# Moving the products, attention outputs and latent queries by 32 bytes in SBUF

**Profiler page.** One profiled execution on the slowest core, in us unless ns is written; L12 is line 12 of the kernel. 1 busy time (PEld: TensorE's weight loads), 2 busy tenths in 40 slices (PEclk: granted clock), 3 DMA queues, 4 the chain that ended last, 5 costly groups with the idle time before them and its releaser, 6 DMA issues.

```text
span 888.6 us, 19378 instructions
## 1 busy us (share of the span) xinstructions
PE 869.6 (98%) x7342; PEld 842.3 (95%) x7342; DVE 702.3 (79%) x1109; ACT 475.4 (54%) x746; POOL 92.4 (10%) x136
## 2 busy tenths in 40 slices
PE   8999999999999999999999999999998999999996
PEld 7888899999999999999999999888998999999996
DVE  4798856899999779888887787888887998766542
ACT  4746565556664558344444566556545754444451
POOL 1031102000001320000011104000010200000000
PEclk8999999999999999999999999999999999999998
DMA  7453337466668985788888857755577468556651
GB/s 265 142 166 117 112 108 278 147 192 220 218 219 266 340 296 168 238 287 288 288 283 301 301 190 261 230 178 189 200 268 264 142 194 281 189 190 191 212 164 48
DMA packets 53335, 191.73 MB, mean 216 GB/s; under 512 B 5920, under 2 KB 6432, under 8 KB 53152
## 3 DMA queue, kind: packets, MB, share of 16 engines
q1 hardware_dynamic: 41760, 149.96, 50.9%
q0 software_dynamic: 10656, 39.33, 13.1%
q10 hardware_dynamic: 864, 1.67, 0.6%
HBM read 189.89 MB, written 1.05 MB: 215 GB/s over the span
## 4 chain that ended last, share of the span: by engine, by line
PE 88%; DVE 7%; issue 1%; ACT 1%; DMA 1%; SPq 0%; POOL 0%; DVEq 0%; ACTq 0%
PE ps L394 26%; PE ps L395 26%; PE ps L396 26%; DVE w_lo L1280 2%; DVE ada_raw L1571 1%; PE ps L468 1%; PE ps L470 1%; PE ps L469 1%; PE ps L590 1%; PE ps L533 1%; DMA raw<-w 1%; PE ps L564 1%; PE ps L401 1%; PE ps L485 0%; PE ps L550 0%
## 5 line engine op out<-in xcount | busy, mean ns | idle before, releaser
L1280 DVE TENSOR_TENSOR w_lo<-raw,w_hi 128x1024 fp32r<-128x1024 f32 x282 | 342.3, 1231 | 95.0 <-ACT w_hi L880 94.5
L394 PE MATMUL ps<-xh,w_hi 128*128 128x256 f32 x1296 | 363.2, 280 | 4.2 <-DVE w_lo L1280 4.2
L395 PE MATMUL ps<-xl,w_hi 128*128 128x256 f32 x1296 | 359.2, 277 | 0.0
L396 PE MATMUL ps<-xh,w_lo 128*128 128x256 f32 x1296 | 359.0, 277 | 0.0
L880 ACT ACTIVATE w_hi<-raw 128x1024 fp32r<-128x1024 f32 x282 | 288.5, 1052 | 49.1 <-PE ps L396 31.7
L394 PEld LDWEIGHTS ps<-xh,w_hi 128*128 128x128 f32 x1296 | 244.6, 189 | 8.1 <-issue 6.4
L395 PEld LDWEIGHTS ps<-xl,w_hi 128*128 128x128 f32 x1296 | 244.0, 188 | 0.6 <-issue 0.5
L396 PEld LDWEIGHTS ps<-xh,w_lo 128*128 128x128 f32 x1296 | 243.8, 188 | 0.0
L394 PE MATMUL ps<-act_hi,w_hi 128*128 128x256 f32 x528 | 148.4, 281 | 0.1
L395 PE MATMUL ps<-act_lo,w_hi 128*128 128x256 f32 x528 | 148.3, 281 | 0.0
L396 PE MATMUL ps<-act_hi,w_lo 128*128 128x256 f32 x528 | 148.3, 281 | 0.0
(11 more groups left out here) (261 smaller groups left out, 1148.0 us busy)
## 6 DMA issues: line engine op xcount, KB each, us to landing
raw<-w SPq DMA_DIRECT2D x282, 512.0 KB, 4.3
ada_raw<-ada_w POOLq DMA_DIRECT2D x72, 512.0 KB, 4.7
X<-x_in SPq DMA_DIRECT2D x4, 256.0 KB, 5.7
bm<-bias_in POOLq DMA_DIRECT2D x1, 1024.0 KB, 8.0
out<-X SPq DMA_DIRECT2D x4, 256.0 KB, 2.4
tab<-tab_in ACTq DMA_DIRECT2D x1, 640.0 KB, 4.2
gmask<-gmask_in ACTq DMA_DIRECT2D x1, 512.0 KB, 5.1
cact<-c_in POOLq DMA_DIRECT2D x1, 512.0 KB, 5.5
```

Of the source, the lines that this page charges most:

```text
L394: pe.matmul(o, lh, rh, start=start, stop=False, skip_group_check=True)
L395: pe.matmul(o, lh, rl, start=False, stop=False, skip_group_check=True)
L396: return pe.matmul(o, ll, rh, start=False, stop=stop, skip_group_check=True)
L1280: v.tensor_tensor(w_lo[:, slot(h), :], raw[:, slot(h), :], w_hi[:, slot(h), :].bitcast(F32), ALU.subtract).then_inc(lo_ready, 1)
```

**Starting point.**

- time, median of 3 runs: 891.87 us (890.37 to 892.1)
- the profiled execution: time, span: 890.41 us, 888.6 us
- TensorE matmul, busy: 869.6 us, 98% of the span, 7342 instructions
- VectorE, busy: 702.3 us, 79%
- ScalarE, busy: 475.4 us, 54%
- chain that ended last: TensorE 88%, VectorE 7%
- granted TensorE clock, mean: 0.991
- HBM: 215 GB/s over the span

**Task.**

```python
# first block: block attention over 8 heads and gated linear attention, then a convolved SwiGLU
proj = rms_norm(x, attn_norm_g) @ w_in
x = x + concat([y_moba, y_gla]) @ w_out
h = causal_dwconv(rms_norm(x, ffn_norm_g) @ w_ffn_up, conv_w, conv_b)
x = x + (silu(h_gate) * h_val) @ w_ffn_down          # the products: 256 x 2816
x = rms_norm(x, final_norm_g)

# second block: SwiGLU, latent attention and chunked attention merged, SwiGLU, all modulated by c
ada = silu(c) @ w_ada + b_ada
x = x + 0.5 * g1 * swiglu(modulate(rmsnorm(x), sh1, sc1), ffn1_w_in, ffn1_w_out)
z = modulate(rmsnorm(x), sh2, sc2) @ w_in
q, kv = rmsnorm(q_lat) @ w_uq, rmsnorm(kv_lat) @ w_ukv   # the latent queries
merged = sigmoid(gate_a) * (mla @ w_branch_a) + sigmoid(gate_b) * (chunked @ w_branch_b)
x = x + g2 * (merged @ w_out)
x = x + 0.5 * g3 * swiglu(modulate(rmsnorm(x), sh3, sc3), ffn2_w_in, ffn2_w_out)
return rmsnorm(x, final_norm)
```

**Modification.** Three paddings change. `on_line` goes from 76 to 70 elements, which puts everything behind it 32 bytes lower: the products, the attention outputs and the latent queries from 96 to 64 modulo 256 bytes, and the attention's other tiles, the tables and the gains with them. `raw_line` grows from 120 to 128, so the un-normalized tiles stay at the address that they had, 96 modulo 256, and `under_lat` shrinks from 256 to 248, so that what follows them keeps the 32 bytes. The weight slots and the normalized activations, which stand ahead of `on_line`, don't move; `xh` and `xl` are at 64 modulo 256 in both kernels.

```diff
         xh = sb("xh", [P, KC, S], F32R)
         xl = sb("xl", [P, KC, S], F32R)
-        sb("on_line", [P, 76])
+        sb("on_line", [P, 70])
         rstd_t = sb("rstd_t", [P, 2])
@@
         ffn = phase([("act_hi", [P, FT, S], F32R), ("act_lo", [P, FT, S], F32R), ("cv", [P, 2, 2, SW], F32),
-                     ("sg", [P, 2, S], F32), ("av", [P, 2, S], F32), ("raw_line", [P, 120], F32),
-                     ("xr_h", [P, KC, XW], F32R), ("xr_l", [P, KC, XW], F32R), ("under_lat", [P, 256], F32),
+                     ("sg", [P, 2, S], F32), ("av", [P, 2, S], F32), ("raw_line", [P, 128], F32),
+                     ("xr_h", [P, KC, XW], F32R), ("xr_l", [P, KC, XW], F32R), ("under_lat", [P, 248], F32),
```

**Outcome.** About level: a run takes 0.32% less time than it did.

The changed kernel takes 888.05 us (median of 7 runs, 886.56 to 891.98) against 891.39 us for the kernel before beside it (median of 7 runs, 890.37 to 892.88). The ratio is 0.9968, with a 95% interval from 0.9956 to 0.9979: faster by 3.3 us by the medians and by 2.9 us by the ratio, about half or less of the 6.6 us that were forecast. The time lies inside the range that was given.

The account below looks back on a forecast made before the run. The prediction took TensorE to set the pace, through the distance between one matmul and the next. It summed 891.9 - 7.6 - 0.5 + 1 to about 885 us and predicted 885.3 us, between 882.0 and 893.0.

Parts of the forecast that it names:

- Step 1: Feed-forward product matmuls: moving their address from 96 to 64 modulo 256 bytes cuts durations from 280 to 276 ns.
- Step 2: Three down-projections: 1584 product matmuls save 4.8 ns each, 7.6 us, with 1 us taken off in the first two.
- the second term: First two down-projections, fuller with modulation rows: 1 us of the products' 7.6 us saving is taken off.
- Step 3: 384 matmuls with attention outputs and 48 with latent queries: up to 2 us possible, 0.5 us counted in the sum.
- The doubt: Activations, always at 64, run at 276 or 281 ns, so little of the 2 us is taken for attention outputs and latent queries.
- Step 4: Products at 64 lock into 281 ns or more, shifted vector tiles lose a little: 893.5 us; chance of slower 0.16.

**Why the prediction had the right direction and the wrong size.**

**The main cause of the measured 3.3 us.** The products' address lets TensorE start a product matmul (one whose moving tile is a product of the feed-forward part) every 113 ns instead of every 118 ns, and only the last down-projection, which has no modulation rows beside it, turns that into time. In the first two, VectorE's and ScalarE's work on residuals, modulation rows and weights takes about as long as TensorE's did: in the second, VectorE reaches the last residual 62.4 us behind the first product, before the change and after. Measured from the first product matmul to the first matmul of the next stage, the first down-projection went from 62.9 to 62.5 us and the second from 62.5 to 62.3 us; the third went from 62.1 to 59.5 us between its first and its last high x high matmul. That is 0.4 + 0.2 + 2.6 = 3.2 us, where the median fell by 3.3 us. That they agree so closely is in part luck: the stages are those of one profiled execution of each kernel, and a second comparison of the same two kernels had the medians 4.4 us apart.

**Step 1, the products' pace hangs on their address: right.** With the products alone at 64 modulo 256 bytes the kernel took 888.35 us, like the whole change beside it (888.35 us). With everything moved but the products it took 891.96 us, and its product matmuls kept their durations of 277, 280 and 285 ns.

**Step 2, "1584 x 4.8 ns = 7.6 us" less 1 us for the first two down-projections: the second term failed.** The pace isn't what failed. In the kernel with the products alone at 64, 98% and more of the matmuls of these two were fast, which here means 277 ns or less. But they gave back almost all of it, 4.7 us of the 5.1 us that 1056 matmuls at 4.8 ns make, where 1 us had been set aside: 5.1 less the 0.4 us by which the two became shorter there (62.9 to 62.7 and 62.5 to 62.3 us). In the changed kernel's own trace they became 0.6 us shorter. The forecast called these stages fuller and put a price on it without following a single weight through the queues. It had read that TensorE sets the pace from the last down-projection alone. TensorE was busy throughout the second one too, and VectorE for 51.14 of 62.50 us, which looks like room. The limit is in the order of the work. VectorE reaches the residual of a finished output late because weights and modulation rows stand before it; ScalarE's queue stands still behind the square of that residual, and with it the next high parts; TensorE then waits for the low part. At the old pace those weights came just in time, and at the new one they came no sooner: in both kernels VectorE reaches the eight residuals of the second down-projection at the same distance from its first product, within 0.02 us. So TensorE waited, 0.6 us inside the second down-projection and 1.0 us before the next stage.

With VectorE's modulation rows cut to 64 of 1024 columns in these two stages, the rest of each sum left out and the loads whole, they took 60.3 and 59.9 us with the products at 64, and 62.9 and 62.5 us with the products at 96. So in these stages VectorE's work held the rest of the gain, and the DMA engines, 0.88 and 0.85 busy against 0.88 and 0.86 with whole rows, did not. In the whole kernel less of it arrived: with the rows cut the two addresses were 5.4 us apart, 885.62 and 891.06 us, where with whole rows it was 3.3 us, and 4.4 us in the second comparison.

**Step 3, 0.5 us from attention outputs and latent queries: 0.2 us came.** The attention outputs, 384 matmuls, changed from a mix of 277, 280 and 285 ns to 281 or 282 ns, in each trace with them at 64. Their two stages took 24.5 and 22.7 us before and 24.4 and 22.6 us after. The forecast had from the activations that 64 allows the fast pace and doesn't force it. That it doesn't force it holds for the attention outputs as well; that it allows it no trace shows for them, as none of their matmuls was fast at 64. The doubt was right, and even the small rest in the sum was too much.

**Step 4, the strongest way to the other side: half of it exists.** It had the products lock into 281 ns. They do so in places: in the two traces of the changed kernel 0.53 and 0.88 of the first down-projection's matmuls were fast, 0.90 and 0.76 of the second's. It cost nothing there, since VectorE held these stages to 62.3 to 62.5 us anyway, and the third was fast in all of its matmuls in each trace with the products at 64.

**What stays open.** In both traces of the changed kernel the first block's up-projection, whose moving tiles and weights the change leaves where they are, ran at 281 instead of 276 ns and took 126.5 instead of 122.5 us. From 170 to 268 us, line 395, in the first trace of the changed kernel:

```profile
L395 PE MATMUL ps<-xl,w_hi x278: 281/281/282, 170.0 to 267.8; 128*128 128x256 f32 x139
```

It did so in all three traces of this layout, the third being that with the rows cut, and in none of the five traces of other layouts: at the old addresses with whole or cut rows, with the products alone or all but the products moved, with the products at 0. The profiled execution of the changed kernel was 1.6 us longer than that of the kernel before, and the stages say why: 4.0 us more in this up-projection, 1.5 us more in a stage at a lower clock, 0.6 us less in another stage and the 3.2 us saved above make 1.7 us. Both profiled executions of the changed kernel took 892.0 us, and its others 886.6 to 888.9 us. That would fit if the stretch were slow only in the profiled ones. It fits too that the kernel with the products alone at 64, whose trace has this up-projection fast, has the same median. But that was only argued: an execution without a profile shows no durations. What sets the pace at the start of a stretch wasn't isolated either. Nor is it known why the two stages with the rows cut gave 4.6 us in the traces and the medians less. And with all but the products moved, or with the products at 0, the kernel came out at ratios of 0.9977 (0.9957 to 0.9997) and 0.9978 (0.9959 to 0.9997) with no down-projection shorter by more than 0.01 us; no stage accounts for that.

**What to carry to other kernels.**

A faster stage pays only up to the next limit, and a mean busy share of 82% on another engine is no proof of room: look at which instruction of which queue waits for a result of the engine that is to become faster or of one that trails it, and multiply the gain by the share of the stages that can take it. Where an engine reaches its results at the same times in both kernels, though another became faster, it has a limit of its own. Where the same operation has two durations in one trace, compare addresses as well as shapes, since a padding of 32 bytes was worth 2.6 us in one stage of 62 us. Judge such a change by the stages and by many unprofiled runs, as the profiled execution here was 4 us slower than the others and would have shown no gain at all.

**What the runs showed of the hardware that had not been expected.**

- A stream of fp32r matmuls, 128x128 by 128x256 at the full clock, has two steady paces when its moving tile is at 64 modulo 256 bytes and its weights are at 128: a matmul every 113 ns (duration 276) or every 118 ns (281). It kept the fast one for up to 1389 matmuls in a row and the slow one for up to 1012. In the traces it changed behind another matmul shape or a wait of TensorE, also one of its weight load alone, of 0.13 us at 280.2 us in the changed kernel. The attention outputs at 64 showed the slow pace only. At 96 the durations go from 277 to 285 ns and average 281; at 0 they are 279 to 285 ns, and none is fast. The Trainium skill, "TensorE: Matmul & The Clock Gate", section "Back-to-back issue gap", says that in a stream of weight loads and matmuls the distance is set by both, pipelined; by its formula for an isolated matmul the estimate is 256 / 2.4 + 2.5 = 109 ns. The traces have 113 ns at best, and in them the distance depends on the address of the moving tile too.
- A short stretch at 1.2 GHz comes or stays away between executions: the mean granted clock of the kernel before was 0.989 in some of its launches and 0.994 in others. In the profiled execution of the changed kernel the last un-normalized stage, with a mean granted clock of 0.93 (full clock being 2.4 GHz), took 25.5 us, where it took 24.0 us in that of the kernel before at the full clock (start and end, length, busy us and instructions of TensorE's matmuls, its weight loads, VectorE, ScalarE and GpSimd, clock, DMA share, GB/s):

```profile
698.20:723.70 25.50, 25.50 (x196) 25.40 (x197) 22.62 (x32) 18.87 (x29) 2.27 (x1) 0.93 0.44 146
```

  A wait of 1.8 us stood before it, and one of 1.6 us before the change. The clock fell in the same way, to a mean of 0.93 in this stage, with all but the products moved, so it isn't the products' doing.
